# An encoder layer in 512-token passes, with the mixing woven between feed-forward products, a tanh SiLU, and weights cast from float32 at each load

**Trace summary.** The page is one execution under the profiler, slowest core; times in us unless marked ns, Lnnn a source line. Parts: engine busy times, 40 slices in busy tenths (PEclk is TensorE's granted clock), DMA queues, the critical chain, the costliest instruction groups (busy, mean ns, idle before and its releaser), DMA issues.

```text
span 2715.7 us, 36835 instructions; the slowest of 8 cores (2704.9 to 2715.7 us)
## 1 busy us (share of the span) xinstructions
PE 2391.7 (88%) x11845; PEld 1100.0 (41%) x12076; DVE 1021.7 (38%) x1635; ACT 781.0 (29%) x1536; POOL 207.9 (8%) x250
## 2 busy tenths in 40 slices
PE   4999888899779988899968998879996999888997
PEld 2444344344334434344423443434442444333443
DVE  3323355233323335523352333653234223552333
ACT  3101266111521026611151112661115111662103
POOL 0000000000300000000030000000003000000003
PEclk9999999999889999999988999999997999999999
DMA  5656300444554330044555433004454554004433
GB/s 136 84 85 102 61 1 1 70 70 72 121 113 76 59 59 1 1 70 70 83 132 96 70 62 55 1 1 70 75 89 132 87 96 74 1 1 70 70 59 89
DMA packets 61297, 181.23 MB, mean 67 GB/s; under 512 B 5056, under 2 KB 5184, under 8 KB 61120
## 3 DMA queue, kind: packets, MB, share of 16 engines
q0 software_dynamic: 51040, 144.23, 33.2%
q1 hardware_dynamic: 10080, 34.62, 4.0%
HBM read 306.27 MB, written 16.78 MB: 119 GB/s over the span
## 4 chain that ended last, share of the span: by engine, by line
PE 75%; issue 7%; ACT 6%; DMA 5%; DVE 5%; POOL 1%; SPq 0%; DVEq 0%; ACTq 0%; another core or an unknown queue 0%; POOLq 0%
PE ps L357 44%; PE ps L369 21%; PE ps L452 5%; DMA out<-H 3%; PE ps L380 2%; PE pst L344 1%; DMA H<-x 1%; DVE JUNK L565 1%; ACT HID L529 1%; ACT RDEN L535 1%; DMA WGU<-wgu 1%; DVE HID L582 1%; DVE XNT L572 1%; PE ps L399 1%; DVE MIXT L632 1%
## 5 line engine op out<-in xcount | busy, mean ns | idle before, releaser
L357 PE MATMUL ps<-XNT,WGU 128*128 128x512 bf16 (+2 forms) x5869 | 1233.6, 370 | 13.9 <-DMA WGU<-wgu 4.7
L357 PEld LDWEIGHTS ps<-XNT,WGU 128*128 128x128 bf16 x5984 | 575.7, 99 | 667.8 <-issue 32.6
L369 PE MATMUL ps<-WD,HID 128*128 128x512 bf16 x2753 | 624.2, 380 | 55.9 <-DVE HID L582 34.8
L503 ACT ACTIVATE SG<-ps 128x512 bf16<-128x512 f32 x374 | 214.0, 572 | 1491.1 <-PE ps L357 1488.1
L582 DVE TENSOR_TENSOR HID<-ps,SG 128x512 bf16<-128x512 f32 x374 | 246.9, 660 | 991.0 <-PE ps L357 965.3
L596 DVE SCALAR_TENSOR_TENSOR H<-ps,H 128x512 f32<-128x512 f32 x512 | 352.8, 691 | 301.0 <-PE ps L369 288.0
L369 PEld LDWEIGHTS ps<-WD,HID 128*128 128x128 bf16 x2816 | 258.0, 97 | 420.3 <-issue 186.1
L660 POOL DMA_DIRECT2D WGU<-wgu x176 | 93.8, 533 | 1913.4 <-PE ps L357 1900.8
L344 PE MATMUL pst<-IDB,XN 128*128 128x128 bf16 x768 | 73.1, 252 | 159.6 <-DVE XNT L572 100.0
L452 PE MATMUL ps<-WOUT,MIXT 128*128 128x512 bf16 x497 | 125.6, 406 | 41.8 <-DVE MIXT L632 41.1
L380 PE MATMUL ps<-WIN,XNTB 128*128 128x512 bf16 (+1 forms) x762 | 145.2, 346 | 9.7 <-DVE XNTB L572 9.4
(11 more groups left out here) (66 smaller groups left out, 871.4 us busy)
## 6 DMA issues: line engine op xcount, KB each, us to landing
WGU<-wgu POOLq DMA_DIRECT2D x176, 512.0 KB, 5.4
WD<-wd POOLq DMA_DIRECT2D x16, 1536.0 KB, 15.4
WD<-wd POOLq DMA_DIRECT2D x16, 1280.0 KB, 12.0
H<-x SPq DMA_DIRECT2D x32, 512.0 KB, 4.4
out<-H SPq DMA_DIRECT2D x32, 512.0 KB, 5.0
WIN<-win POOLq DMA_DIRECT2D x1, 2560.0 KB, 31.6
WOUT<-wout POOLq DMA_DIRECT2D x1, 2048.0 KB, 26.0
BPOOL<-bpool POOLq DMA_DIRECT2D x1, 640.0 KB, 17.7
```

Source lines behind the costliest of these rows:

```text
L357: ins = pe.matmul(out=bank(key)[:, 0:nn], lhsT=wv[:, h, k, :], rhs=XNT[:, k, o:o + nn], start=(k == 0), stop=(k == 7))
L369: ins = pe.matmul(out=bank(key)[:], lhsT=HID[:, ci, li * 128:(li + 1) * 128], rhs=WD[:, ci, nh * 512:(nh + 1) * 512], start=(ci == 0), sto ...
L503: act.activation(out=SG[:, pair % 2, 0:nn], in_=bank(key)[:, 0:nn], func=AF.Silu).then_inc(free[use[key][0]], 1)
```

**Timings so far.**

| | before |
|---|---|
| time, median of 3 | 2722.16 us (2717.44 to 2907.76) |
| the profiled execution's own time, and its span | 2717.22 us, 2715.7 us |
| spans of the 8 cores | 2704.9 to 2715.7 us |
| mean granted TensorE clock, per core | 0.960 to 0.963 of full speed |
| TensorE idle within the span | 324.0 us |
| HBM read and written | 306.27 and 16.78 MB |

**Task.**

```python
def swiglu(x, w_gate, w_up, w_down):
    return (jax.nn.silu(x @ w_gate) * (x @ w_up)) @ w_down
...
def window_attention(q, k, v, sink):
...
    scores = jnp.where(valid[None, :, None, None], scores, -1e30)
    sink_l = sink.astype(jnp.float32).reshape(N_KV_HEADS, G)[None, None, :, :, None, None]
    m = jnp.maximum(jnp.max(scores, axis=-1, keepdims=True), sink_l)
    p = jnp.exp(scores - m)
    denom = jnp.sum(p, axis=-1, keepdims=True) + jnp.exp(sink_l - m)
    p = (p / denom).astype(v.dtype)
...
def multiscale_pool(u, w_pool, pool_scale):
...
    d = (mean - uf).reshape(B, S, N_POOL_GROUPS, POOL_GROUP_WIDTH)
    y = jnp.einsum('bsgc,gcd->bsgd', d, w_pool.astype(jnp.float32)).reshape(B, S, POOL_WIDTH)
    return (y * pool_scale.astype(jnp.float32)).astype(u.dtype)
...
def reference(x, ...):
...
        h = h + 0.5 * swiglu(rms_norm(h, ffn1_norm[l]), ffn1_w_gate[l], ffn1_w_up[l], ffn1_w_down[l])
        u = rms_norm(h, mix_norm[l]) @ w_in[l]
        q, k, v, pc = jnp.split(u, [ATTN_WIDTH, ATTN_WIDTH + KV_WIDTH, ATTN_WIDTH + 2 * KV_WIDTH], axis=-1)
        q = apply_partial_rope(q.reshape(B, S, N_ATTN_HEADS, HEAD_DIM), cos, sin)
        k = apply_partial_rope(k.reshape(B, S, N_KV_HEADS, HEAD_DIM), cos, sin)
        v = v.reshape(B, S, N_KV_HEADS, HEAD_DIM)
        a = window_attention(q, k, v, sink_logits[l])
        p = multiscale_pool(pc, pool_w[l], pool_scale[l])
        h = h + jnp.concatenate([a, p], axis=-1) @ w_out[l]
        h = h + 0.5 * swiglu(rms_norm(h, ffn2_norm[l]), ffn2_w_gate[l], ffn2_w_up[l], ffn2_w_down[l])
    return rms_norm(h, final_norm)
```

**Patch.** The passes have 512 tokens (the first feed-forward call has 640), so that there are sixteen feed-forward calls instead of eight; `feed_forward_calls` orders them. Each call has three weight blocks of 8, 7 and 7 chunks. The mixing of four tiles is cut into slots that are spread between the products of the next first-feed-forward call (the last one's between those of a second-feed-forward call); the norms for the next call are spread over the second-feed-forward calls. SiLU becomes tanh on ScalarE with an added multiply on VectorE, and the factor 0.5 goes into the 0.25 of the addition to `H`. The mask is applied by GpSimd to the probabilities, the sink is added on VectorE, and the pool projection is folded once into the output weights. Sums of squares all go to ScalarE, the power -0.5 to GpSimd. Chunks and blocks of weights come from float32 through the casting DMA, as before, through four `WGU` buffers and one `WD` buffer. The core of the diff:

```diff
-NT_ALL = 32
+NT = 32
 NCH = 22
-BLOCKS = [list(range(0, 6)), list(range(6, 12)), list(range(12, 17)), list(range(17, 22))]
-NPASS = 4
-TPP = 8
-HS = 10
-NEG = -30000.0
+BLOCKS = [list(range(0, 8)), list(range(8, 15)), list(range(15, 22))]
+LAST = len(BLOCKS) - 1
+HS = 13
+RING = (4, 5, 6)
+TB = 7
...
+def feed_forward_calls():
+
+    first = [list(range(0, 5))] + [list(range(4 * p + 1, min(4 * p + 5, NT))) for p in range(1, 8)]
+    calls = [Call(0, 0, first[0], 0, 0)]
+    for p in range(8):
+        if p < 7:
+            calls.append(Call(len(calls), 0, first[p + 1], 1, p + 1))
+        calls.append(Call(len(calls), 1, list(range(4 * p, 4 * p + 4)), 0 if p < 7 else 1, p))
+    return calls
...
+        for i in tiles + [None]:
+            o = None if i == tiles[0] else (tiles[-1] if i is None else i - 1)
+            t = i + 2 if i is not None and i + 2 <= min(4 * p + 4, NT - 1) else None
+            L = [[] for _ in range(14)]
+            if i is not None:
+                nb = len(around(i))
+                L[0] += [("sc", i, 0)]
+                L[2] += [("sc", i, 1)]
+                if nb == 3:
+                    L[4] += [("sc", i, 2)]
+                L[9] += [("pv", i, 0)]
+                L[10] += [("pv", i, 1)]
+                L[12] += [("rc", i, 0), ("pd", i), ("rc", i, 1)]
+                L[13] += [("rc", i, 2), ("rc", i, 3)]
+            if t is not None:
+                L[0] += [("xs", t, 1)]
+                L[1] += [("nt", t, 1)]
+                L[3] += [("wq", t)]
+                L[6] += [("wp", t)]
+                L[11] += [("wk", t)]
+                L[13] += [("qkt", t)]
+                if t + 1 <= min(4 * p + 4, NT - 1):
+                    L[13] += [("sq", t + 1, 1)]
+            if o is not None:
+                L[0].insert(0, ("nm", o))
+                L[5] += [("op", o, 0)]
+                L[7] += [("op", o, 1)]
+                L[8] += [("sq", o, 2)]
+                L[10] += [("xs", o, 2)]
+                L[12].insert(0, ("nt", o, 2, buf, o - tiles[0]))
+            if i is None:
+                L = [L[0], [], L[5], L[7], L[8], [], L[10], [], L[12]]
+            slots += L
...
+        if call.no == 0:
+            slots = [[]] * 12 + [[("fold", g, nh)] for g in range(4) for nh in range(2)] + pre_slots(calls[1].tiles, 1)
+        elif call.n == 0:
+            slots = mix_slots(call.rnd - 1, 0)
+        elif call.rnd == 6:
+            slots = mix_slots(7, 1)
+        elif call.rnd < 6:
+            slots = pre_slots(calls[call.no + 1].tiles, 1)
+        else:
+            slots = []
...
+        spots = []
         for b, chunks in enumerate(BLOCKS):
-            if b != 0:
-                steps.append(("wd", p, n, b))
-            if p == 0 and n == 0 and b >= 1:
-                steps.append(("late", b))
-            for ci, c in enumerate(chunks):
+            for ch in chunks:
+                for o, gt in call.groups:
+                    spots += [8 * len(gt) / 4, 8 * len(gt) / 4]
+            spots += [len(chunks)] * (2 * len(tiles))
+        total = sum(spots) - 20
+        at = []
+        acc = 0.0
+        k = 0
+        for w in spots:
+            acc += w
+            m = 0
+            while k + m < len(slots) and (k + m + 0.5) / len(slots) * total <= acc:
+                m += 1
+            at.append(slots[k:k + m])
+            k += m
+        at[-1] = at[-1] + slots[k:]
+        at.reverse()
...
+                    steps.append(("gate", g, gi, u, call, ci, o, gt))
+                    spot()
+                    steps.append(("up", g, gi, u, call, ci, o, gt))
+                    use["chunk", g] = use["up", g, gi]
+                    if gi == len(call.groups) - 1:
+                        load_chunk(g + 4)
+                    if ci == 1 and gi == 0:
+                        steps.append(("wd", call, b))
+                    spot()
...
+        XNT = [sb("XNT1", [128, 8, 640], BF16), sb("XNT2", [128, 8, 512], BF16)]
+        HID = sb("HID", [128, 8, 640], BF16)
+        WD = sb("WD", [128, 8, D], BF16)
+        WGU = sb("WGU", [128, 4, 2048], BF16)
...
-        PT = HID[:].rearrange("p a b -> p (a b)")[:, 0:6144].rearrange("p (s k b n) -> p s k b n", s=2, k=2, b=3)
...
+                        pe.matmul(out=bank(key)[:], lhsT=KT[kv * 64:(kv + 1) * 64, j % 4, :],
+                                  rhs=QT[kv * 64:(kv + 1) * 64, i % 2, :, :], start=True,
+                                  stop=True).then_inc(full[use[key][0]], 1)
...
-                        if j != i:
-                            ins = pe.matmul(out=bank(key)[:], lhsT=IDB[:], rhs=NEGM[:, 0 if j < i else 1, :],
-                                            start=False, stop=True)
...
-                    pe.matmul(out=bank(key)[:], lhsT=ONEROW[0:1, kv, :], rhs=ESROW[0:1, kv, :],
-                              start=False, stop=True).then_inc(full[use[key][0]], 1)
...
-                elif step[0] == "py":
-                    i = step[1]
-                    pe.wait_ge(free[6], use["py", i][1])
-                    pe.wait_ge(s_wb, 48)
-                    for g in range(4):
-                        ins = pe.matmul(out=PS[6][:, g * 128:(g + 1) * 128], lhsT=WPOOL[:, g, :], rhs=DT[:, g, :],
-                                        start=True, stop=True)
...
-                    act.activation(out=SG[:, pair % 2, 0:nn], in_=bank(key)[:, 0:nn],
-                                   func=AF.Silu).then_inc(free[use[key][0]], 1)
+                    if u >= 2:
+                        before = use["unit", u - 2]
+                        act.wait_ge(free[use[before][0]], done(before))
+                    act.activation(out=TH[:, u % 2, 0:nn], in_=bank(key)[:, 0:nn], func=AF.Tanh,
+                                   scale=0.5).then_inc(s_th, 1)
...
+                    dve.wait_ge(s_th, u + 1)
+                    dve.scalar_tensor_tensor(out=SG[:, u % 2, 0:nn], in0=TH[:, u % 2, 0:nn], scalar=1.0,
+                                             in1=bank(kg)[:, 0:nn], op0=ALU.add,
+                                             op1=ALU.mult).then_inc(free[use[kg][0]], 1)
                     dve.wait_ge(full[use[ku][0]], done(ku))
                     dve.wait_ge(free[use[kg][0]], done(kg))
-                    dve.tensor_tensor(out=HID[:, ci, o:o + nn], in0=bank(ku)[:, 0:nn], in1=SG[:, pair % 2, 0:nn],
-                                      op=ALU.mult).then_inc(free[use[ku][0]], 1)
+                    dve.tensor_tensor(out=HID[:, ci, o * 128:o * 128 + nn], in0=bank(ku)[:, 0:nn],
+                                      in1=SG[:, u % 2, 0:nn], op=ALU.mult).then_inc(free[use[ku][0]], 1)
...
-                    dve.scalar_tensor_tensor(out=hs, in0=bank(key)[:], scalar=0.5, in1=hs, op0=ALU.mult,
+                    dve.scalar_tensor_tensor(out=hs, in0=bank(key)[:], scalar=0.25, in1=hs, op0=ALU.mult,
...
+                    _, g, n, rnd, c = step
                     if g >= 4:
                         key = ("chunk", g - 4)
                         pool.wait_ge(full[use[key][0]], done(key))
-                    pool.dma_start(out=WGU[:, g % 4, :], in_=wgu_d[n][c]).then_inc(s_wgu[g % 4], 16)
+                    pool.dma_start(out=WGU[:, g % 4, :], in_=wgu_d[n][c]).then_inc(s_cast[g % 4], 16)
                 elif step[0] == "wd":
-                    _, p, n, b = step
+                    _, call, b = step
                     chunks = BLOCKS[b]
-                    before = (p, n, b - 1) if b else ((p, 0, LAST) if n else (p - 1, 1, LAST))
-                    if before[0] >= 0:
-                        key = ("block",) + before
+                    if call.no or b:
+                        key = ("block", call.no, b - 1) if b else ("block", call.no - 1, LAST)
                         pool.wait_ge(full[use[key][0]], done(key))
                     pool.dma_start(out=WD[:, 0:len(chunks), :],
-                                   in_=wd_d[n][chunks[0] * 128:(chunks[-1] + 1) * 128, :].rearrange(
-                                       "(c p) n -> p c n", p=128)).then_inc(s_wd, 16)
...
+                elif step[0] == "sq":
+                    no = step[3]
+                    pool.wait_ge(s_sq, no + 1)
+                    pool.tensor_scalar(out=ST[:, no, 1:2], in0=ST[:, no, 0:1], scalar1=1.0 / D, scalar2=1e-6,
+                                       op0=ALU.mult, op1=ALU.add).then_inc(s_ms, 1)
+                    pool.wait_ge(s_ms, no + 1)
+                    pool.tensor_tensor(out=ST[:, no, 1:2], in0=ST[:, no, 1:2], in1=MHALF[:],
+                                       op=ALU.pow).then_inc(s_rs, 1)
+                elif step[0] == "sc":
+                    _, i, bi, j = step
+                    if j != i:
+                        for kv in range(2):
+                            key = ("sc", i, kv, bi)
+                            pool.wait_ge(free[use[key][0]], done(key))
+
+                        sign = 1 if j < i else -1
```

(161 more changed lines are left out.)

649 lines of the change are left out of this document (255 added, 394 removed).

**Forecast.** The prediction took TensorE to bound the kernel before (busy 2392 of 2716 us). It summed 2342 of work, 120 of other waits, 215 of weight stalls and 10 for tiles to 2687, about 2690 us, range 2540 to 2850.

**After the run.** The edit saved 3.7% of the run time.

| | before | after |
|---|---|---|
| time, median | 2719.8 us of 4 runs | 2618.99 us of 4 runs (2612.62 to 2622.22) |
| ratio to before | | 0.963, 95% interval 0.960 to 0.966 |
| the profiled execution's own time, and its span | 2717.22 us, 2715.7 us | 2612.62 us, 2611.0 us |
| TensorE busy in the span | 2391.7 us | 2318.8 us |
| TensorE idle, waiting for weights | 4.7 us | 164.4 us |

The kernel is 101 us faster, 3.7%. The last three lines are the whole balance of the two spans: 73 us less work, 191 us less idle time outside the weights, 160 us more waits for weights, together 105 us. Some executions run in a slower state, in which the cores of one die show a lower granted clock (0.81 instead of 0.97 in one of them) and take longer; the median before contains one such time, 2907.76 us, and the ratio and all that follows leave them out.

A forecast was written before the change was run, and what follows sets the result against it.

The forecast's parts named there:

- 10 us for input and output tiles: On the DMA engines: input and output tiles share them with the weight stream, costing 10 us.
- TensorE's work, 2342 us: Whole kernel: 1858 us of feed-forward products stay; mask, sink and pool projection products go, 50 us, leaving about 2342 us.
- The added multiply on VectorE: Per chunk in the feed-forward calls: the extra multiply stays hidden, since VectorE is 38% busy.
- The other waits, 120 us: TensorE outside the weight stream: weaving fills most idle time; 120 us stay for start, end and late operands.
- The mechanism of the weight waits: Eight calls without mixing: the seventh chunk's weights queue behind the block's 2 MB down weights (about 15 us, one buffer).
- the size of that stall: Calls without mixing: with the casting queue saturated at 138 GB/s, 8 to 10 us per block, 215 us in all.
- The prediction's own faster rival: Casting queue keeps 160 GB/s, the mean of its share: near 2580 us; faster by over 2% was given 0.38.

**Why the prediction was right or wrong.**

The prediction was 2690 us: TensorE's work 2342 us, 120 us of waits outside the weight stream, 215 us of waits for weights in the calls without mixing, and 10 us for input and output tiles. Measured were a median of 2619 us and a span of 2611 us, within the range that was given, but the gain is over three times the forecast 30 us.

**Main cause of the outcome: the weave.** The kernel is 101 us faster because the waits of the mixing, and of the norms ahead of a pass, are filled with feed-forward products. TensorE's idle time outside the weights fell from 319 to 128 us. With the mixing of a call done in one piece instead of spread, and all else of the change in place, the kernel took 3317 us, and that idle time was 493 us. Against this gain of 191 us stand 160 us of new waits for weights, which come with the shorter passes: the kernel before in 512-token passes, with only the loads and norms of its input tiles rearranged to fit, took 3014 us and waited 158 us for weights. TensorE's work is 73 us less; the products taken off it are 67 us of busy time when put back as products with zeros, but cost only 28 us of the kernel's time.

**TensorE's work, 2342 us: nearly right.** It was 2319 us. The forecast took 50 us off for masks, sink and pool projection; put back, these products are 67 us of busy time, so this term was 17 us too small. The added multiply on VectorE stays hidden, as forecast: no wait of TensorE in the kernel after ends with it.

**The other waits, 120 us: right in sum.** They were 128 us, start and end included; that no single part of the 120 us was worked out makes the closeness partly luck. Most woven calls have only 9 to 14 us of idle time each; 42 us of operand waits fall in the first call, where VectorE stands 34 us for a 2 MB load of output weights that the folded projection needs.

**The mechanism of the weight waits: right.** The forecast had the seventh chunk queue behind the block's down weights, in the calls without mixing, and there it is: six chunks of a block run, and TensorE then stands still until the seventh, issued 2.9 us behind the down weights, has come (3.8 us in the block shown, 17 us in the three blocks of that call). With the down memory split into two buffers, so that the next block's down weights load during this block's products (six smaller blocks per call instead of three), 14 us of the 164 us of chunk waits were left and the kernel took 2515 us.

**The step that failed: the size of that stall.** The prediction took the casting queue to be saturated at 138 GB/s, from a 15 us stretch of the trace before that was 0.97 busy, and from it 8 to 10 us of stall per block, 215 us of stalls in all, and 10 us for tiles. Measured are 164 us for weights, 61 us less; the three stalls of the call without mixing are 17.0 us together, 5.7 us each in the mean. In the saturated stretch after, the queue moved 203 GB/s at a DMA share of 1.07, so 138 was no ceiling. The stretch before, in parts (bounds, length, busy time by engine, clock, DMA share, GB/s):

```profile
559.00:561.00 2.00, 2.00 (x11) 0.92 (x10) 0.00 (x0) 0.60 (x1) 0.00 (x0) 1.00 1.10 201
563.00:569.00 6.00, 5.95 (x28) 2.74 (x28) 1.34 (x2) 1.19 (x2) 0.29 (x1) 1.00 1.07 159
569.00:575.00 6.00, 6.00 (x30) 2.73 (x28) 0.73 (x2) 1.19 (x2) 0.24 (x1) 1.00 0.81 105
```

Around its start the queue ran at 201 GB/s, later at 159 with the same full share, and at the end, with a share of only 0.81, at 105. So part of the 138 is a queue that wasn't full, and part a full queue that moved less. Averaged over its own busy time the queue after moved 174 GB/s (281.21 MB in 61.8% of 2611 us). The prediction's own faster rival had 160 GB/s; by the prediction's steps (a chunk per 3.5 us of TensorE, 3.3 us of DMA per chunk, 11.5 or 13.1 us for a block's down weights) that rate gives an estimated 4 to 6 us of stall per block, close to the 5.7 us. The steps were right, then, and the rate in them was too low. The 61 us, and 23 us of work too many, less 8 us of other waits too few, are the 76 us between the sum of 2687 us and the span.

The same step had the reason half wrong. It argued that a call's 17.3 MB need 122 us at that rate and so exceed the 119 us of TensorE's work. With two buffers the same bytes pass within a call of 120 us with 2.7 us of idle time. The bytes fit; what does not fit is the window: with one buffer the engines move nothing in the down products (0 GB/s over 10 us), and the down weights and the chunks must all pass between one block's last down product and the next one's first. That fits what the other two edits measured. With the down weights cut into pieces between the chunks 135 us of weight waits stayed in an execution of 2602 us, 99 us of them now for the down weights. With half of each chunk left unloaded 144 us stayed (2601 us): the transfer of down weights ahead of the seventh chunk was no faster (16 to 19 us to land, where it took 15 to 19), and in one block the nearly full queue moved only 136 GB/s meanwhile.

The waits cost more than themselves. In the call without mixing shown above the granted clock is 0.94 on average; in the call of the kernel with two buffers, where the waits are gone, it is 1.00. TensorE stood still for 7.7 us up to 1087.4 us and for 3.8 us up to 1135.8 us, and in or just after each of these waits the clock was at half its full level (1.2 instead of 2.4 GHz):

```profile
1085.00:1091.50 6.50, 4.09 (x10) 1.50 (x11) 0.00 (x0) 0.09 (x1) 0.00 (x0) 0.50 1.06 214
1136.20:1139.40 3.20, 3.20 (x10) 1.07 (x8) 0.00 (x0) 0.08 (x1) 0.00 (x0) 0.50 1.06 213
```

This is the rule that the Trainium skill gives in "TensorE: Matmul & The Clock Gate", Part 1: the throttled state is the default, and activity releases it. The trace agrees, by the clocks just given.

What stays open: the weave in 1024-token passes was not tried, so its gain free of the doubled weights is known only as the fall of the other waits, 191 us. The tanh SiLU and the work moved between VectorE, ScalarE and GpSimd were not tried alone; with all of them in place and the mixing in one piece the kernel took 3317 us, more than the 3014 us of the kernel before in 512-token passes, so without a weave they show no gain. That piece is a worse order than the staged mixing of the kernel before, so how the gain divides between them and the weave stays open too.

**What to carry to other kernels.**

Weaving a latency-bound stage between the products of a dense one can be worth several times what single products taken off the bound engine are, but halving the pass to make room for it doubles the weight stream, and that has to be counted with it. When an engine waits for weights, first see whether the DMA engines idle at other times: a large transfer into a single buffer at the head of a queue makes the small ones behind it late, and two half-size buffers in the same memory can cure what neither reordering nor fewer bytes does. A transfer rate averaged over one stretch is not a queue's ceiling: the queue may not be full to the end of it, and a full or nearly full queue moved from 136 to 203 GB/s here.

**What the runs showed of the hardware.**

The time of a packet on the casting queue went nearly by its bytes, but much of it varied. In the trace of the kernel after, half of the 4096-byte packets (a gate and up chunk) took 324 ns or less and half of the 2048-byte packets (down weights) 173 ns or less; sixteen engines with such packets move 202 and 189 GB/s. The means were longer, 370 and 190 ns, because some packets took far longer. With half of each gate and up chunk left out the queue had the same 98,368 packets, and its bytes fell by 32% (281.21 to 189.98 MB), but the time of its packets only by 22%: 0.618 of 16 engines over 2611 us is 262 ns per packet, 0.481 over 2599 us is 203 ns. The 2048-byte packets took 214 ns in the mean there. What slows single packets no run shows.

The queue's 203 GB/s are written bytes; read are float32, twice as many (582 MB read from HBM in all, 281 MB of bf16 written by this queue), so this core read about 406 GB/s over 22 us, an estimate. The Trainium skill, "DMA: Bandwidth & Descriptors", Specifications, gives about 358 GB/s of HBM bandwidth per core, as half of what a memory stack gives its two cores. Here the estimate stands above that half for the stretch; what the neighbouring core read in the same 22 us is not known.

The cores drifted apart in the kernel after and not with two down buffers. Its profiled execution has spans of 2579.9 to 2611.0 us, and of each pair of neighbours (0 and 1, 2 and 3, and so on) one is 20 to 24 us longer. With two down buffers the eight spans lie between 2505.2 and 2512.8 us. That neighbours contend for memory while both wait for weights is a guess; no run shows it.
